# Prefix decays summed tile by tile in 256 columns, and the meta tokens' outer product in one pass

## The diff under test

- The decay sums go tile by tile. The first tile's sum and the second's are formed one after the other in half A of the bank: `later` adds what lies after each row of a tile, the exponential is read out, and `rest` completes the tile's total for the next one. The matmuls with `ones` are gone. Exponential, product with the keys, `hi` and `lo` are done per tile in 256 columns.
- TensorE takes the `rest` of a group's second tile between the two halves of the next outer product. ScalarE takes the ranks of the chain after next (`rank_copy`) between the exponential and the `hi` keys of a group's second tile, and VectorE its rest likewise.
- The meta tokens stand three times in the edge tile (rows 64 to 111). The left operand of their outer product holds hi, lo, hi in the three copies and the right one hi, hi, lo, so that one matmul replaces three passes; `key_lo` and `split_x_lo` build these operands with two VectorE operations each for that tile.

```diff
-        def decay_sums(pe, g):
-            pe.wait_ge(la_lo_ready, g + 1)
...
-            for i, la in enumerate((la_hi, la_lo)):
-                nc.tensor.matmul(bank[:, B_DECAY, :], later, la[:], ...)
-            for la in (la_hi, la_lo):
-                ins = nc.tensor.matmul(bank[:, B_DECAY, Bq], ones, la[:, A], ...)
-            ins.then_inc(decay_ready, 1)
-        def decay_carry(pe, g):
-            pe.wait_ge(dec_out, g + 1)
-            for la in (la_hi, la_lo):
-                nc.tensor.matmul(bank[:, B_DECAY, :], rest, la[:], ...)
-            for la in (la_hi, la_lo):
-                ins = nc.tensor.matmul(bank[:, B_DECAY, A], ones, la[:, Bq], ...)
-            ins.then_inc(carried, 1)
+        def decay_sum(pe, i):
+            if i % 2 == 0:
+                pe.wait_ge(la_lo_ready, i // 2 + 1)
...
+            if i % 2:
+                tile_rest(pe, i - 1)
+            for n, la in enumerate((la_hi, la_lo)):
+                ins = nc.tensor.matmul(bank[:, B_DECAY, A], later, la[:, half_of(i)], ...)
+            ins.then_inc(decay_ready, 1)
+        def tile_rest(pe, i):
+            pe.wait_ge(dec_out, i + 1)
+            for la in (la_hi, la_lo):
+                ins = nc.tensor.matmul(bank[:, B_DECAY, A], rest, la[:, half_of(i)], ...)
+            if i % 2:
+                ins.then_inc(carried, 1)
...
         def prefix_sum(pe, i, pairs=(0, 1)):
-            pe.wait_ge(kd_lo_ready, i // 2 + 1)
+            pe.wait_ge(kd_lo_ready, i + 1)
...
-                    ins = three_pass(bank[:, B_SUM + 2 * p + half, :], ..., i == 0, i == PRE)
+                    if i == PRE:
+                        ins = nc.tensor.matmul(o, kd_lo[:, c], x_slot(x_lo, i)[:, h], start=False, stop=True)
+                    else:
+                        ins = three_pass(o, kd_hi[:, c], kd_lo[:, c], x_slot(x_hi, i)[:, h], ...)
...
         def split_x_lo(dve, i):
+            if i == PRE:
+                nc.vector.tensor_scalar(lo, hi, vld[:, V_HI_X], None, ALU.mult).then_inc(x_mix, 1)
+                dve.wait_ge(x_mix, 1)
+                nc.vector.scalar_tensor_tensor(out=lo, in0=x_in[...], scalar=vld[:, V_LO_X], in1=lo,
+                                               op0=ALU.mult, op1=ALU.add).then_inc(x_lo_ready, 1)
+                return
...
+        def key_lo(dve, i):
+            dve.wait_ge(kd_hi_ready, i + 1)
+            if i == PRE:
+                dve.wait_ge(sum_done, PRE)
+                nc.vector.tensor_scalar(kd_lo[:, c], kd_hi[:, c], vld[:, V_HI], None, ALU.mult).then_inc(edge_mix, 1)
+                dve.wait_ge(edge_mix, 1)
+                nc.vector.scalar_tensor_tensor(out=kd_lo[:, c], in0=tile_keys(i), scalar=vld[:, V_LO],
+                                               in1=kd_lo[:, c], op0=ALU.mult, op1=ALU.add).then_inc(kd_lo_ready, 1)
+                return
...
 # TensorE's list
                 for g in range(GROUPS - 1):
                     prefix_sum(pe, 2 * g, (0,))
                     logits(pe, g + 2)
+                    tile_rest(pe, 2 * g + 1)
                     prefix_sum(pe, 2 * g, (1,))
                     prefix_sum(pe, 2 * g + 1)
                     if g + 2 < GROUPS:
                         keys_of(tile_no(g + 2, 1))
-                        decay_sums(pe, g + 1)
+                        decay_sum(pe, 2 * g + 2)
                     if g + 3 < GROUPS:
                         keys_of(tile_no(g + 3, 0))
-                        decay_carry(pe, g + 1)
+                        decay_sum(pe, 2 * g + 3)
                         rank_transpose(pe, g + 3)
...
 # ScalarE's list
                 for g in range(GROUPS - 1):
-                    rank_copy(act, g + 2)
...
                     split_x_hi(act, act_copy, 2 * g + 4)
+                    decay_exp(act, 2 * g + 2)
                     if g + 2 < GROUPS:
                         squares(act, tile_no(g + 2, 1))
-                    decay_exp(act, g + 1)
-                    key_hi(act, g + 1)
+                    key_hi(act, 2 * g + 2)
                     if g < 4:
                         units(N_GG + g)
+                    decay_exp(act, 2 * g + 3)
+                    rank_copy(act, g + 3)
+                    key_hi(act, 2 * g + 3)
...
-                decay_exp(act, GROUPS)
+                decay_exp(act, PRE)
+                key_hi(act, PRE)
...
                 for t in range(OWN):
                     gg_silu(act, t)
-                key_hi(act, GROUPS)
 # VectorE's list
                 for g in range(GROUPS - 1):
-                    rank_rest(dve, g + 2)
...
+                    if g + 2 < GROUPS:
+                        key_out(dve, tile_no(g + 2, 1))
                     if 0 < g < 5:
                         units(N_GG + g - 1)
-                    key_decay(dve, g + 1)
-                    if g + 2 < GROUPS:
-                        key_out(dve, tile_no(g + 2, 1))
-                    key_lo(dve, g + 1)
-                rank_rest(dve, LAST_CHAIN)
+                    key_decay(dve, 2 * g + 2)
+                    key_lo(dve, 2 * g + 2)
+                    key_decay(dve, 2 * g + 3)
+                    rank_rest(dve, g + 3)
+                    key_lo(dve, 2 * g + 3)
...
-                units(N_GV + 2, N_GV + 3)
-                key_decay(dve, GROUPS)
-                key_lo(dve, GROUPS)
+                units(N_GV + 2)
+                key_decay(dve, PRE)
+                units(N_GV + 3)
+                key_lo(dve, PRE)
```

More of the change, by code:

```diff
@@ L41 @@
 STACK = 3 * 32
+COPIES = 3
+V_LO, V_HI_X, V_LO_X, V_HI, VALID = TILES, TILES + 1, TILES + 2, TILES + 3, TILES + 4
 STAGE, RING, WIDE = 6, 4, 6
 FIRST, HALVES = 2, 4
-C_ID, C_TRI, C_CHUNK, CONSTS = 0, P, 2 * P, 2 * P + 2
-S_LATER, S_REST, S_ONES, S_ROW, S_MASK, S_W2 = 0, P, 2 * P, 3 * P, 3 * P + CH, 3 * P + CH + WIN
+C_ID, C_TRI, C_CHUNK, C_EDGE, CONSTS = 0, P, 2 * P, 2 * P + 2, 3 * P + 2
+S_LATER, S_REST, S_ROW, S_MASK, S_W2 = 0, P, 2 * P, 2 * P + CH, 2 * P + CH + WIN
 SETUP = S_W2 + GK
@@ L116, in build @@
         ident, tri = cst[:, C_ID:C_ID + P], cst[:, C_TRI:C_TRI + P]
-        carry = alloc("carry", [P, 3 * P], F32R)
-        later, rest, ones = (carry[:, i:i + P] for i in (S_LATER, S_REST, S_ONES))
+        carry = alloc("carry", [P, 2 * P], F32R)
+        later, rest = (carry[:, i:i + P] for i in (S_LATER, S_REST))
         n1 = alloc("n1", [P, KT])
@@ L124, in build @@
         nsink = alloc("nsink", [P, QH])
-        vld = alloc("vld", [P, TILES])
+        vld = alloc("vld", [P, VALID])
         row_ind = alloc("row_ind", [P, CH], BF16)
@@ L191, in build @@
         setup_sb = q_sb[:].rearrange("p a n -> p (a n)")[:, 0:SETUP - S_ROW]
-        carry_sb = kk[:, 0, 0:3 * P]
+        carry_sb = kk[:, 0, 0:2 * P]
         mix_swa, fwb = q_tok, q_tok[:].rearrange("p t n -> p (t n)")
@@ L234, in build @@
         la_hi_ready, la_lo_ready = sem("la_hi_ready"), sem("la_lo_ready")
-        decay_ready, dec_out, carried = sem("decay_ready"), sem("dec_out"), sem("carried")
+        decay_ready, dec_out = sem("decay_ready"), sem("dec_out")
+        carried = sem("carried")
+        edge_mix, x_mix = sem("edge_mix"), sem("x_mix")
         kdec_ready, kd_hi_ready, kd_lo_ready = sem("kdec_ready"), sem("kd_hi_ready"), sem("kd_lo_ready")
@@ L473, in split_x_lo @@
             dve.wait_ge(x_hi_ready, i + 1)
+            if i == PRE:
+                hi, lo = x_slot(x_hi, i), x_slot(x_lo, i)
+                nc.vector.tensor_scalar(lo, hi.bitcast(F32), vld[:, V_HI_X:V_HI_X + 1], None, ALU.mult).then_inc(x_mix, 1)
+                dve.wait_ge(x_mix, 1)
+                nc.vector.scalar_tensor_tensor(out=lo, in0=x_in[:, (EDGE + 1 + i) % 2, :], scalar=vld[:, V_LO_X:V_LO_X + 1],
+                                               in1=lo.bitcast(F32), op0=ALU.mult, op1=ALU.add).then_inc(x_lo_ready, 1)
+                return
             nc.vector.tensor_tensor(x_slot(x_lo, i), x_in[:, (EDGE + 1 + i) % 2, :], x_slot(x_hi, i).bitcast(F32),
@@ L522, in key_out @@
                     if i >= 4:
-                        dve.wait_ge(kd_hi_ready, i // 2 - 1)
+                        dve.wait_ge(kd_hi_ready, 2 * (i // 2) - 2)
                     dst = kk[:, (i // 2) % 2, (i % 2) * GK:(i % 2 + 1) * GK]
@@ L647, in build, with half_of @@
         A, Bq = slice(0, GK), slice(GK, 2 * GK)
-        def decay_sums(pe, g):
-            pe.wait_ge(la_lo_ready, g + 1)
-            if g == 0:
+        def half_of(i):
+            return A if i == PRE or i % 2 == 0 else Bq
+        def decay_sum(pe, i):
+            if i % 2 == 0:
+                pe.wait_ge(la_lo_ready, i // 2 + 1)
+            if i == 0:
                 pe.wait_ge(own_exp, 1)
                 pe.wait_ge(carry_set, 1)
-            for i, la in enumerate((la_hi, la_lo)):
-                nc.tensor.matmul(bank[:, B_DECAY, :], later, la[:], start=g == 0 and i == 0, stop=False,
-                                 skip_group_check=True)
-            for la in (la_hi, la_lo):
```

(97 more changed lines are left out.)

## The computation

```python
# h = 48 pad rows, 16 meta tokens, 2048 frames; chunks of 64 rows
k     = where(valid, k, 0);  log_a = where(valid, log_sigmoid(rank @ w2 + b) / 16, 0)
cum   = cumsum(log_a, within a chunk);  total = cum[last of the chunk]
kdec  = k * exp(total - cum)
U     = einsum("bncht,bnchv->bnhtv", kdec, v)          # one outer product per chunk
S_c   = exp(total_c) * S_{c-1} + U_c                   # every frame of chunk c reads S_c
out   = einsum("bnchk,bnhkv->bnchv", q, S)
```

## Baseline

| | before |
|---|---|
| time, two runs | 418.69 and 434.52 us, median 426.61 us |
| profiled execution: its own time | 418.97 us |
| its span, slowest core (all cores) | 416.8 us (412.8 to 416.8 us) |
| mean granted clock, core by core | 0.992 to 0.998 |
| busy: PE / DVE / ACT | 404.1 us (97%) / 254.1 us (61%) / 222.1 us (53%) |
| chain that ended last, by engine | PE 85%, DMA 5%, DVE 3%, ACT 2% |
| DMA | 69.77 MB, mean 167 GB/s |

### Profiler output for the unedited kernel

One profiled execution on the slowest core, in us unless ns is written; L12 is line 12 of the kernel. 1 busy time (PEld: TensorE's weight loads), 2 busy tenths in 40 slices (PEclk: granted clock), 3 DMA queues, 4 the chain that ended last, 5 costly groups with the idle time before them and its releaser, 6 DMA issues.

```text
span 416.8 us, 5985 instructions; the slowest of 8 cores (412.8 to 416.8 us)
## 1 busy us (share of the span) xinstructions
PE 404.1 (97%) x2301; PEld 340.8 (82%) x2301; DVE 254.1 (61%) x372; ACT 222.1 (53%) x351; POOL 22.9 (5%) x48
## 2 busy tenths in 40 slices
PE   7989999999999999999999999999999999999993
PEld 3779988788898888889788888888888888889982
DVE  2765885676798765566878755455446445545425
ACT  3673776558677754755546645444444444435304
POOL 0001110001121100020200000000000000000001
PEclk9999999989999999999999999999999999999998
DMA  7989350945755366325553675556555555553002
GB/s 210 305 230 289 132 155 17 276 130 153 197 169 185 102 185 219 107 96 151 171 185 101 219 235 186 185 188 199 177 193 189 194 186 189 183 197 107 2 0 101
DMA packets 21770, 69.77 MB, mean 167 GB/s; under 512 B 2800, under 2 KB 4080, under 8 KB 21744
## 3 DMA queue, kind: packets, MB, share of 16 engines
q1 hardware_dynamic: 21024, 68.35, 51.7%
q10 hardware_dynamic: 720, 1.05, 0.9%
HBM read 68.35 MB, written 1.05 MB: 166 GB/s over the span
## 4 chain that ended last, share of the span: by engine, by line
PE 85%; DMA 5%; DVE 3%; issue 2%; SPq 2%; ACT 2%; POOLq 0%; POOL 0%; DVEq 0%; ACTq 0%
PE bank L333 25%; PE bank L335 25%; PE bank L334 25%; DMA stage<-in_w 3%; DMA x_in<-in_x 2%; PE bank L1200 1%; PE bank L813 1%; PE bank L811 1%; SPq L446 1%; PE bank L656 1%; DVE x_lo L474 1%; PE bank L743 1%; DVE kd_lo L704 1%; PE bank L578 1%; SPq L318 1%
## 5 line engine op out<-in xcount | busy, mean ns | idle before, releaser
L310 DVE TENSOR_TENSOR w_lo<-stage,w_hi 128x1024 fp32r<-128x1024 f32 x48 | 58.8, 1224 | 49.0 <-ACT w_hi L301 48.5
L301 ACT ACTIVATE w_hi<-stage 128x1024 fp32r<-128x1024 f32 x48 | 50.9, 1060 | 62.4 <-PE bank L335 62.4
L333 PE MATMUL bank<-w_hi,xo_lo 128*128 128x512 f32 (+1 forms) x192 | 71.6, 373 | 2.5 <-DVE w_lo L328 1.5
L335 PE MATMUL bank<-w_hi,xo_hi 128*128 128x512 f32 (+1 forms) x192 | 70.6, 368 | 0.0
L334 PE MATMUL bank<-w_lo,xo_hi 128*128 128x512 f32 (+1 forms) x192 | 70.5, 367 | 0.0
L310 DVE TENSOR_TENSOR wkg_lo<-stage,wkg_hi 128x1024 fp32r<-128x1024 f32 x26 | 32.7, 1258 | 30.4 <-ACT wkg_hi L301 30.2
L333 PEld LDWEIGHTS bank<-w_hi,xo_lo 128*128 128x128 f32 x192 | 36.2, 188 | 10.5 <-DVE w_lo L328 3.2
L301 ACT ACTIVATE wkg_hi<-stage 128x1024 fp32r<-128x1024 f32 x26 | 27.5, 1058 | 27.1 <-PE bank L335 27.1
L335 PEld LDWEIGHTS bank<-w_hi,xo_hi 128*128 128x128 f32 x192 | 36.2, 188 | 6.1
L334 PEld LDWEIGHTS bank<-w_lo,xo_hi 128*128 128x128 f32 x192 | 36.2, 189 | 5.7
L333 PE MATMUL bank<-wkg_hi,xt_lo 128*128 128x272 f32 (+1 forms) x128 | 38.8, 303 | 0.0
(11 more groups left out here) (208 smaller groups left out, 737.9 us busy)
## 6 DMA issues: line engine op xcount, KB each, us to landing
stage<-in_w SPq DMA_DIRECT2D x86, 512.0 KB, 4.3
x_in<-in_x SPq DMA_DIRECT2D x16, 512.0 KB, 5.0
xt_in<-in_xt SPq DMA_DIRECT2D x14, 512.0 KB, 5.0
stage<-in_w ACTq DMA_DIRECT2D x4, 256.0 KB, 8.4
stage<-in_w SPq DMA_DIRECT2D x4, 256.0 KB, 9.3
x_own<-in_x SPq DMA_DIRECT2D x2, 512.0 KB, 9.3
out<-x_own SPq DMA_DIRECT2D x4, 256.0 KB, 2.5
stage<-in_w SPq DMA_DIRECT2D x2, 408.0 KB, 7.4
```

The lines of the kernel that those rows point to most:

```text
L301: ins = nc.scalar.activation(hi, stage[n % STAGE][:, c], ACT.Copy)
L310: ins = nc.vector.tensor_tensor(lo, stage[n % STAGE][:, c], hi.bitcast(F32), ALU.subtract)
L333: nc.tensor.matmul(o, a_l, b_h, start=first, stop=False)
L335: return nc.tensor.matmul(o, a_h, b_h, start=False, stop=last)
```

## Forecast, written ahead of the run

The prediction took the kernel to be bound by TensorE, busy for 404.1 of 416.8 us. Matmuls saved (3.1 and 1.9 us) and new waits gave 418.97 - 5.0 + 0.3 = 414.3 us, between 411.5 and 418.5 us.

## On the chip

Run time went up by 2.4%.

The changed kernel is slower: the median of its runs is 429.81 us (426.11 to 433.70, 11 runs), that of the kernel before, with the runs made beside it, 418.86 us (10 runs). The ratio is 1.0243, with a 95% interval of 1.0203 to 1.0283. In many executions, whatever the kernel, two or more cores ran at a mean granted clock of 0.80 to 0.93; the ratios and the times of the experiments leave these executions out (ratios also those more than 1.5% above the fastest of their kernel), and mean spans count only cores above 0.96.

A forecast was written before the change was run, and what follows sets the result against it.

The forecast's parts named there:

- I allow 0.3 us for new waits there and none elsewhere.: Meta tile, where the keys' rest, now two dependent VectorE operations, ended just as TensorE reached them: 0.3 us of new waits.
- its busy share, 61%: VectorE gets more instructions but is busy for only 61%, so the other engines were expected to keep ahead of TensorE.
- 0.96 us of decay sums per group: Prefix stage, each group: eight matmuls of 256 columns at 0.12 us each, in place of 1.40 us.
- the 5.0 us forecast: Whole saving on TensorE: 3.1 us from decay sums of seven groups and 1.9 us from the meta tokens' outer product.
- the 0.44 us: Decay sums in the prefix stage: 0.44 us less for each of seven groups, 3.1 us together.
- the 1.9 us: Meta tokens' outer product: 4 matmuls kept of 12 of 512 columns, at 0.24 us each, 1.9 us less.
- The strongest way to a slower kernel.: Second turn in each of seven groups not hidden: 1.1 us waiting each, 7.7 us, giving 422 us; slower by over 2%: 0.05.
- The chance of 0.05 for slower: Whole kernel: slower by over 2% had a chance of 0.05, within 2% 0.87, faster by over 2% 0.08.

## Looking back

### Why the prediction was wrong

**The main cause.** The change moved one call on VectorE's list: the one that takes the keys and gate ranks of a group's second tile out of PSUM. It had stood behind the product of the decays with the first tile's keys; now it stands ahead of it and of the split of a block of weights. The call needs the tile's row scale, which comes after a load, ScalarE's squares and GpSimd's power. So VectorE stood 2.1 us there, with everything that TensorE waits for behind it, and TensorE's waits for the rests (`lo`) of the decayed keys went from 0.6 to 7.0 us. With the call alone put back the kernel took 415.5 to 418.9 us (a fifth execution 422.1 us), 0.9958 (0.9902 to 1.0015) of the time before. The kernel before with the call alone moved ahead took 425.5 to 429.9 us. The changed kernel without the wait for the scale in that call took 417.4 us.

**The second move.** In mean spans of cores the change lost 9.5 us (414.1 to 423.6 us), the moved call alone 6.9 us. Most of the other 2.6 us come from ScalarE's list, where the change put the first tile's exponential, which waits for TensorE's decay sum, ahead of the squares that the scale needs: with the squares first again, and the call still moved, the mean span was 420.9 us. With the call put back the place of the exponential did no harm (412.5 us).

**"I allow 0.3 us for new waits there and none elsewhere."** This is the step that failed: no new waits were allowed in the groups, and 7.0 us of waiting for the decayed keys came there. The prediction judged VectorE by its busy share, 61%, and by the number of its operations. Neither tells what an engine with a fixed order does when an operation early on its list waits for something late. The diff showed the moved call, and the code its wait for `rstd_ready`; the prediction didn't ask when that semaphore comes.

**Why the loss comes in every group.** These are VectorE's starts of one operation (the rounding of the odd tile's rows), one in each group, on core 5: first and last of four in the kernel before, four in the changed kernel, first and last of four in the one with the call put back:

```profile
101.25 0.69 DVE L470 CAST x_hi<-x_in 128x1024 fp32r<-128x1024 f32 x1 [0.53 <-PE bank L335]
...
141.89 0.69 DVE L470 CAST x_hi<-x_in 128x1024 fp32r<-128x1024 f32 x1 [0.56 <-PE bank L335]
```

```profile
98.75 0.69 DVE L475 CAST x_hi<-x_in 128x1024 fp32r<-128x1024 f32 x1
114.63 0.69 DVE L475 CAST x_hi<-x_in 128x1024 fp32r<-128x1024 f32 x1
130.49 0.70 DVE L475 CAST x_hi<-x_in 128x1024 fp32r<-128x1024 f32 x1
147.37 0.69 DVE L475 CAST x_hi<-x_in 128x1024 fp32r<-128x1024 f32 x1 [1.13 <-PE bank L340]
```

```profile
98.08 0.69 DVE L475 CAST x_hi<-x_in 128x1024 fp32r<-128x1024 f32 x1 [0.19 <-PE bank L340]
...
138.39 0.69 DVE L475 CAST x_hi<-x_in 128x1024 fp32r<-128x1024 f32 x1 [0.46 <-PE bank L340]
```

A group takes (141.89 - 101.25) / 3 = 13.55 us before, 15.88, 15.86 and 16.88 us in the changed kernel, and 13.44 us with the call put back. Before, VectorE came to this operation early and waited for TensorE; in two of the three groups of the changed kernel it comes late and no longer does.

The 15.88 us are a closed loop, in which each step starts as the one before it ends. On core 2 TensorE began an outer product at 101.63 us and ended the next group's first decay sum (L674) at 111.71 us, 10.08 us later. Then came the exponential (111.75 us), the squares (112.03 us), the scale (until 114.08 us), the moved call, the weights' split, product, hi and lo (until 117.46 us), and TensorE's next outer product at 117.51 us, 15.88 us after the last. With the squares first that link to TensorE is cut, and the next load holds the squares instead: VectorE frees the buffer after this rounding and its rest, and the load takes 3.0 us or more from its issue. Groups at the full clock then took 15.0 to 16.5 us, by when the load landed.

**The terms of the sum.** The matmuls' prices were right: 0.96 us of decay sums per group, as forecast. But of the 5.0 us forecast the kernel with the call put back shows 1.6 us (mean span of cores 412.5 against 414.1 us), and a group only 13.55 - 13.44 = 0.11 us of the 0.44 us. TensorE's weight loads for the transposes of the gate ranks now wait for the ranks, 1.3 us in four groups in that kernel, which the kernel before didn't have on the same cores (0 and 5). A wait for the attention's probabilities takes 0.9 us, where there were 0.2 us before; a second exponential now stands ahead of their copy on ScalarE's list. A new wait for the summed state takes 0.7 us. That is 2.7 us more than before; the other 0.7 us of the 3.4 us weren't followed. From the edge tile's decay matmul to the transposes of the sums, where the meta tokens' one-pass product lies, it was 10.38 us before and 8.99 us in that kernel on core 5: 1.4 of the 1.9 us, with the 0.7 us of the last new wait inside, so that this term was about right.

**"The strongest way to a slower kernel."** The prediction named the second turn of exponential, product, hi and lo, not hidden, at 422 us. That rival had the direction right and the mechanism wrong: with the two turns in place and the call put back no wait of TensorE's matmuls for the lo keys is left. The chance of 0.05 for slower was far too small for a diff that reorders two engines' lists.

**The clock.** On the slowest core (core 2) of the changed kernel the granted clock was 0.57, 0.58 and 0.61 in the 4 us after the three waits of 2.1 us, and 1.00 between them; that is 1.2 GHz in most of these 4 us, and 512 columns took 0.43 us in place of 0.23 us. Two of its stretches (from and to in us, length, busy time of PE, PEld, DVE, ACT and POOL with their instructions, granted clock, DMA share, GB/s):

```profile
117.50:121.50 4.00, 3.99 (x13) 3.27 (x13) 2.39 (x4) 3.59 (x8) 0.00 (x0) 0.57 0.01 2
122.00:134.00 12.00, 10.28 (x71) 9.48 (x69) 8.67 (x14) 6.08 (x11) 1.50 (x4) 1.00 0.60 213
```

All cores together, 19 of the 24 waits of 2.1 us had such a fall at their end. The groups with a fall took 16.8 to 17.1 us, those without 15.9 to 16.0 us. On core 5 TensorE's stretch from the outer product to the end of the decay sum took 11.08 us in the one group with a fall, in place of 10.08 us, so one fall costs about 1.0 us. 30 zero matmuls put into each of these waits kept the clock at 1.00 on all six cores that can be compared, in 18 waits of 18. So it is shown that these falls need TensorE's standing idle; that it doesn't always bring one, the other five waits show. By this estimate they make 3 us on the slowest core and 2.4 us in the mean (19 falls on 8 cores), of losses of 11.5 and 9.5 us. They don't explain why the cores' spans run from 419.2 to 428.3 us while the 7.0 us are the same on every core: core 2 began the outer product ahead of the first wait of 2.1 us at 101.6 us, core 5 the same one at 94.5 us. So 7.1 of the 9.1 us between them came before, some of it with a clock of 0.50 for 4 us from 85 us on. Such a fall, before any wait for the lo keys, four cores of the kernel before have too (0.83 from 80 to 90 us).

The page "TensorE: Matmul & The Clock Gate" of the Trainium skill says in its section "What's actually happening" that the gate sets the rate "based on how busy the PE has been recently"; the trace of the slowest core agrees, with 1.00 before these waits and 0.57 to 0.61 after them.

### What to carry to other kernels

When a diff moves a call on an engine's list, list what the call waits for and when that comes, and then what stands behind it that the bottleneck needs; a low busy share of the engine says nothing on it. A value that hangs on a load, a reduction and a third engine belongs behind the work that is ready, and the reduction that it needs belongs ahead of work that waits for the bottleneck. Where the bottleneck engine and the others wait for each other in turn in every group, taking work from the one gains little until the other gets shorter: here 0.44 us of matmuls taken out of a group gave 0.11 us, as TensorE then waited 0.3 us for the ranks.

### What the runs showed of the hardware

- Idle stretches of TensorE of 2.1 us, one in each group of 16 us, were followed by some 4 us at 1.2 GHz (granted clock 0.57 to 0.61 on core 2) in 19 of 24 cases, and with zero matmuls in these stretches in none of 18. In the kernel before with the call moved ahead, 24 idle stretches of 1.2 to 2.9 us had a fall at only four.
- The load of 512 KB of rows that stands once in every group took 3.0 to 4.8 us from issue to landing in most groups, and up to 6.0 us in a few; it can set when the row scale comes.
- The power of a single column on GpSimd took 0.55 us in some instances and 1.42 us in others of the same shape, in both kernels.
